# Layer 1 of a two-layer decoder trunk: v projected ahead of u, with v's norm, the memory head and the spatial product among u's matmuls, halved turns of the probabilities, and fixed tables for the splits

**Profiler page.** The page is one execution under the profiler, slowest core; times in us unless marked ns, Lnnn a source line. Parts: engine busy times, 40 slices in busy tenths (PEclk is TensorE's granted clock), DMA queues, the critical chain, the costliest instruction groups (busy, mean ns, idle before and its releaser), DMA issues.

```text
span 509.7 us, 7058 instructions; the slowest of 8 cores (504.0 to 509.7 us)
## 1 busy us (share of the span) xinstructions
PE 472.8 (93%) x2702; PEld 410.6 (81%) x2702; DVE 382.5 (75%) x492; ACT 309.9 (61%) x407; POOL 17.3 (3%) x14
## 2 busy tenths in 40 slices
PE   6799999999999999876999999998977999999993
PEld 3799888989889988755888888897856678888883
DVE  4585736664455526776999898999986899899985
ACT  3564553443334425555788777768865598878861
POOL 0000000000000000010000300020200000030000
PEclk9799999999999999998999999999997999999997
DMA  8998231223113203697999999999996559999951
GB/s 237 309 324 276 103 127 42 84 82 100 66 42 125 84 0 125 191 350 245 293 304 319 350 318 323 346 342 302 346 357 222 208 173 324 341 340 305 342 197 42
DMA packets 32021, 114.76 MB, mean 225 GB/s; under 512 B 3690, under 2 KB 4074, under 8 KB 31988
## 3 DMA queue, kind: packets, MB, share of 16 engines
q1 hardware_dynamic: 29672, 107.77, 64.3%
q10 hardware_dynamic: 2316, 6.55, 3.9%
HBM read 113.78 MB, written 0.52 MB: 224 GB/s over the span
## 4 chain that ended last, share of the span: by engine, by line
PE 78%; DVE 13%; issue 3%; ACT 3%; DMA 2%; SPq 0%; DVEq 0%; ACTq 0%
PE ps L459 23%; PE ps L460 23%; PE ps L461 23%; DVE low L441 4%; DMA raw<-xT 2%; PE ps L762 2%; PE ps L719 2%; PE ps L1002 1%; PE ps L466 1%; PE ps L660 1%; PE ps L659 1%; DVE K L559 1%; DVE Pr L692 1%; PE ps L801 1%; DVE PT L735 1%
## 5 line engine op out<-in xcount | busy, mean ns | idle before, releaser
L441 DVE TENSOR_TENSOR low<-raw,high 128x1024 fp32r<-128x1024 f32 x190 | 228.2, 1246 | 13.5 <-ACT high L436 11.8
L436 ACT ACTIVATE high<-raw 128x1024 fp32r<-128x1024 f32 x190 | 194.1, 1057 | 28.2 <-PE ps L461 26.2
L459 PE MATMUL ps<-high,rTh 128*128 128x512 f32 (+1 forms) x208 | 81.8, 393 | 3.7 <-DVE rTl L930 2.4
L461 PE MATMUL ps<-high,rTl 128*128 128x512 f32 (+1 forms) x208 | 80.3, 386 | 0.0
L460 PE MATMUL ps<-low,rTh 128*128 128x512 f32 (+1 forms) x208 | 80.2, 386 | 0.0
L459 PE MATMUL ps<-high,xTh 128*128 128x256 f32 (+1 forms) x208 | 62.3, 300 | 6.6 <-DVE low L441 3.3
L460 PE MATMUL ps<-low,xTh 128*128 128x256 f32 (+1 forms) x208 | 61.7, 297 | 0.0
L461 PE MATMUL ps<-high,xTl 128*128 128x256 f32 (+1 forms) x208 | 61.6, 296 | 0.0
L459 PEld LDWEIGHTS ps<-high,rTh 128*128 128x128 f32 x208 | 39.1, 188 | 12.5 <-DVE rTl L930 3.1
L459 PEld LDWEIGHTS ps<-high,xTh 128*128 128x128 f32 x208 | 41.0, 197 | 8.5 <-DVE low L441 4.2
L461 PEld LDWEIGHTS ps<-high,rTl 128*128 128x128 f32 x208 | 39.1, 188 | 8.1
(11 more groups left out here) (126 smaller groups left out, 725.3 us busy)
## 6 DMA issues: line engine op xcount, KB each, us to landing
raw<-w SPq DMA_DIRECT2D x190, 512.0 KB, 11.7
B<-bias ACTq DMA_DIRECT2D x12, 512.0 KB, 3.3
raw<-xT SPq DMA_DIRECT2D x8, 512.0 KB, 13.2
raw<-memT SPq DMA_DIRECT2D x4, 512.0 KB, 10.7
wsT<-wsT SPq DMA_DIRECT2D x1, 768.0 KB, 17.3
X<-x SPq DMA_DIRECT2D x1, 512.0 KB, 8.9
out<-X SPq DMA_DIRECT2D x2, 256.0 KB, 2.1
folds<-folds ACTq DMA_DIRECT2D x1, 96.0 KB, 7.4
```

The source lines that it names most:

```text
L436: nc.scalar.activation(high, raws[RAW_SLOT[u]][:, :], ACT.Copy).then_inc(sem("unit_high"), 1)
L441: nc.vector.tensor_tensor(low, raws[RAW_SLOT[u]][:, :], high.bitcast(F32), ALU.subtract).then_inc(sem("unit_low"), 1)
L459: nc.tensor.matmul(dst, xh, wh, start=first, stop=False)
L461: return nc.tensor.matmul(dst, xl, wh, start=False, stop=last)
```

**Timings so far.**

- Time, median of 2 runs: 509.19 us (509.13 to 509.26)
- Time of the profiled execution: 511.54 us
- Span of the core in the page (core 3, the slowest): 509.7 us
- Spans of the eight cores: 504.0 to 509.7 us
- Mean granted TensorE clock, core 3: 0.974
- Busy, core 3: PE, DVE, ACT: 472.8, 382.5, 309.9 us
- Bytes moved by DMA: 114.76 MB, mean 225 GB/s

**Task.**

```python
def causal_chunk_sgu(u, v, ln_g, ln_b, w_s, b_s):
    v = layer_norm(v, ln_g, ln_b)
    vc = v.reshape(B, S // CHUNK, CHUNK, N_SGU_GROUPS, SGU_GROUP_DIM)
    ws = w_s * jnp.tril(jnp.ones((CHUNK, CHUNK), w_s.dtype))
    mixed = jnp.einsum('gts,bnsgc->bntgc', ws, vc) + b_s.T[None, None, :, :, None]
    return u * mixed.reshape(B, S, SGU_WIDTH)
...
        mk, mv = jnp.split(mem @ w_mem_kv[i], 2, axis=-1)
        if i % 2 == 0:
            q, k, v, qm = jnp.split(x @ a_w_in[j], [DIL_WIDTH, 2 * DIL_WIDTH, 3 * DIL_WIDTH], axis=-1)
            mix = dilated_attention(q, k, v)
        else:
            u, v, qm = jnp.split(x @ b_w_in[j], [SGU_WIDTH, 2 * SGU_WIDTH], axis=-1)
            mix = causal_chunk_sgu(jax.nn.gelu(u), jax.nn.gelu(v), sgu_ln_g[j], sgu_ln_b[j], sgu_w_s[j], sgu_b_s[j])
        mo = memory_attention(qm, mk, mv)
        y = jnp.concatenate([mix, mo], axis=-1) @ w_out[i]
        x = layer_norm(DN_ALPHA * x + y, ln_mix_g[i], ln_mix_b[i])
        f = (jax.nn.silu(x @ w_gate[i]) * (x @ w_up[i])) @ w_down[i]
        x = layer_norm(DN_ALPHA * x + f, ln_ffn_g[i], ln_ffn_b[i])
```

**Modification.**

1. In layer 1 the group order becomes qm with a third of v, the rest of v (now group 1), two thirds of u (group 2), the last third of u (group 3). Groups 1 and 2 are computed in halves. The memory head's scores stand between the halves of group 1, v's norm, the exponentials and the turn of the probabilities around and between the halves of group 2, and the spatial product, the memory head and the first turn of the gated product ahead of group 3. The second gate and the second turn come later, the turn just ahead of the last two output tiles. The two dummy matmuls (`keep_awake(2, 7)`) are dropped, and a small GELU is run behind the square root on ACT.
2. The turn of every head's probabilities, 8 transposes, is signalled in two halves, and ACT and DVE take each half by itself.
3. The four raw buffers that share memory with the values of heads 4 to 7 are free after head 7, no longer after head 11.
4. The greedy rule is replaced by two tables that say, for each step, how many units ACT and DVE split ahead of it and behind it; the two engines have separate tables.

```diff
--- before.py
+++ after.py
@@ -61,7 +61,8 @@
     return units
 
 
-B_UNITS = (4, 2, 4, 4)
+B_UNITS = (4, 4, 4, 2)
+B_HALVED = (1, 2)
 OUT_ORDER = (6, 7, 0, 1, 2, 3, 4, 5)
 TAIL = 2
 
@@ -102,8 +103,9 @@
           ("wo", 0, 2), ("wo", 0, 3), ("A", 10), ("T", 11), ("wo", 0, 4), ("A", 11), ("F", 5), ("wo", 0, 5)]
     for L in range(2):
         if L:
-            s += [("b", 0, 0), ("b", 1, 0), ("qturn", 1), ("b", 2, 0), ("S", "m1"), ("b", 2, 1), ("b", 3, 0), ("T", "m1"), ("sgu",), ("A", "m1"),
-                  ("F", "m1"), ("wo", 1, 6), ("wo", 1, 7), ("sturn",)] + [("wo", 1, k) for k in OUT_ORDER[2:-TAIL]] + [("tail", 2)]
+            s += [("b", 0, 0), ("b", 1, 0), ("qturn", 1), ("S", "m1"), ("b", 1, 1), ("vnorm", 0), ("b", 2, 0), ("vnorm", 1), ("b", 2, 1),
+                  ("T", "m1"), ("sgu",), ("A", "m1"), ("sturn", 0), ("b", 3, 0), ("gate",), ("F", "m1"), ("wo", 1, 6), ("wo", 1, 7)]
+            s += [("wo", 1, k) for k in OUT_ORDER[2:-TAIL]] + [("sturn", 1), ("tail", 2)]
 
         s += [("norm", 2 * L)] + ([("mk", 1, t) for t in range(2)] if L == 0 else [])
         s += [("xturn", 2 * L), ("g", L, 0), ("u", L, 0)]
@@ -153,7 +155,7 @@
...
@@ -214,56 +216,50 @@
...
-AHEAD = 13
-SPLITS = [[] for _ in STEPS]
-
-
-def free_at(u):
-
-    if UNITS[u][0] == "x":
-        return 0
-    if UNITS[u][0] == "mem":
-        return STEP_AT["T", NH - 1] + 1 if UNITS[u][1] else 0
-    before = PAIR_BEFORE[u]
-    if before is None:
-        return STEP_AT[LAST_KEYS] + 1 if PAIR_SLOT[u] >= FROM_X[1] else 0
-    step = STEPS[RELEASED[before]]
-    return RELEASED[before] + (before not in RELEASES or before == units_of(step)[-1] or step[0] == "tail")
-
-
-
-PACE = {"q": 4, "g": 4, "u": 4, "b": 3, "v": 2, "mk": 2, "mv": 2, "norm": 1, "xturn": 3, "k": 0, "hturn": 0, "tail": 0,
-        ("A", 10): 2, ("T", 11): 2, ("A", 11): 2, ("F", 5): 0, ("norm", 0): 5, ("xturn", 1): 4, ("b", 0): 6, ("b", 1): 0,
-        ("S", "m1"): 2, ("b", 3): 0, ("T", "m1"): 0, ("norm", 2): 0, ("xturn", 2): 5}
-
-
-def pace(step):
-    if step[0] in ("mk", "mv") and step[1]:
-        return 0
-    return PACE.get(step, PACE.get(step[:2], PACE.get(step[0], 1)))
-
-
-_latest, _next = {}, len(STEPS)
-for _u in reversed(range(len(UNITS))):
-    _latest[_u] = _next = min(_next, first_use(_u))
-_at = 0
-for _u in range(len(UNITS)):
-    _at = max(_at, first_use(_u) - (AHEAD if _at else 2), free_at(_u))
-    while 0 < _at < _latest[_u] and len(SPLITS[_at]) >= pace(STEPS[_at]):
-        _at += 1
-    assert _at <= _latest[_u], UNITS[_u]
-    SPLITS[_at].append(_u)
-
-
-
-_split_at = {u: i for i, units in enumerate(SPLITS) for u in units}
-_free = [0] * (RAW0 + RAW_K) + [STEP_AT[LAST_KEYS] + 1] * RAW_X + [STEP_AT["A", NH - 1] + 1] * RAW_V
+HIGHS_AT = (5, 1, 1, 0, 0, 1, 1, 1, 0, 3, 0, 0, 1, 1, 1, 0, 2, 1, 0, 1, 0, 0, 0, 5, 0, 0, 2, 0, 0, 0, 0, 1, 0, 0, 0, 0, 0,
...
+LOWS_AT = (5, 0, 1, 0, 1, 3, 0, 0, 0, 1, 2, 0, 0, 1, 2, 0, 2, 1, 0, 1, 0, 0, 0, 5, 0, 0, 2, 0, 0, 0, 0, 1, 0, 0, 0, 0, 0,
...
+
+def spread(counts):
+
+    at, u = [], 0
+    for n in counts:
+        at.append(range(u, u + n))
+        u += n
+    assert u == len(UNITS) and len(at) == 2 * len(STEPS)
+    return at
+
+
+HIGHS, LOWS = spread(HIGHS_AT), spread(LOWS_AT)
+_split_at = {u: i for i, units in enumerate(LOWS) for u in units}
+_free = [0] * (RAW0 + RAW_K) + [2 * STEP_AT[LAST_KEYS] + 2] * RAW_X + [2 * STEP_AT["A", 7] + 2] * RAW_V
...
@@ -408,7 +404,7 @@
         if RAW_BEFORE[u] is not None:
             sp.wait_ge(sem("unit_low"), RAW_BEFORE[u] + 1)
         elif RAW_SLOT[u] >= FROM_X[0] + RAW_X:
-            sp.wait_ge(sem("weighted"), HEAD_AT[NH - 1] + 1)
+            sp.wait_ge(sem("weighted"), HEAD_AT[7] + 1)
         elif RAW_SLOT[u] >= FROM_X[0]:
             sp.wait_ge(*group_done(LAST_KEYS))
         name = UNITS[u]
...
@@ -714,26 +710,31 @@
         i = HEAD_AT[h]
         pe.wait_ge(sem("scaled"), i + 1)
         if i:
-            pe.wait_ge(sem("turned_low"), i)
-        for t in range(KT):
-            mm = nc.tensor.transpose(bank(turn_bank(h), P, t * P), Pr[i % 2][:, t * P:t * P + P], ident[:, :])
-        mm.then_inc(sem("turned"), 1)
-
-    def turned_probs(h):
-        b = turn_bank(h)
-        return ps[:, 512 * b:512 * b + S].rearrange("p (t q) -> p t q", q=P)
+            pe.wait_ge(sem("turned_low"), 2 * i)
+        for j in range(2):
+            for t in range(4 * j, 4 * j + 4):
+                mm = nc.tensor.transpose(bank(turn_bank(h), P, t * P), Pr[i % 2][:, t * P:t * P + P], ident[:, :])
+            mm.then_inc(sem("turned"), 1)
+
+    def turned_probs(h, j):
+        return bank(turn_bank(h) + j).rearrange("p (t q) -> p t q", q=P)
+
+    def half(j):
+        return slice(4 * j, 4 * j + 4)
 
     def T_act(act, h):
         i = HEAD_AT[h]
-        act.wait_ge(sem("turned"), i + 1)
-        if i:
-            act.wait_ge(sem("weighted"), i)
-        nc.scalar.activation(PT[:, :, 0:P], turned_probs(h), ACT.Copy).then_inc(sem("turned_high"), 1)
+        for j in range(2):
+            act.wait_ge(sem("turned"), 2 * i + j + 1)
+            if i and j == 0:
+                act.wait_ge(sem("weighted"), i)
+            nc.scalar.activation(PT[:, half(j), 0:P], turned_probs(h, j), ACT.Copy).then_inc(sem("turned_high"), 1)
 
     def T_dve(dve, h):
-        dve.wait_ge(sem("turned_high"), HEAD_AT[h] + 1)
-        nc.vector.tensor_tensor(PT[:, :, P:2 * P], turned_probs(h), PT[:, :, 0:P].bitcast(F32),
-                                ALU.subtract).then_inc(sem("turned_low"), 1)
+        for j in range(2):
+            dve.wait_ge(sem("turned_high"), 2 * HEAD_AT[h] + j + 1)
+            nc.vector.tensor_tensor(PT[:, half(j), P:2 * P], turned_probs(h, j), PT[:, half(j), 0:P].bitcast(F32),
+                                    ALU.subtract).then_inc(sem("turned_low"), 1)
 
     def team(h):
         return h if is_mem(h) else h // 2
@@ -745,20 +746,24 @@
 
     def A_pe(pe, h):
         i, q = HEAD_AT[h], team(h)
-        pe.wait_ge(sem("turned_low"), i + 1)
+        pe.wait_ge(sem("turned_low"), 2 * i + 1)
         if TEAM_AT[q]:
             pe.wait_ge(sem("mix_low"), TEAM_AT[q])
         if is_mem(h):
             L = int(h == "m1")
             pe.wait_ge(*group_out(("mv", L, 1)))
             if L:
-                pe.wait_ge(sem("gelu"), 2)
+                pe.wait_ge(sem("gelu"), 1)
             for m in range(4):
+                if m == 2:
+                    pe.wait_ge(sem("turned_low"), 2 * i + 2)
                 for t in range(2):
                     mm = nc.tensor.matmul(out_slot(h, m), mV[:, t, m, :], PT[:, 2 * m + t, :], start=t == 0, stop=t == 1)
         else:
             pe.wait_ge(*group_out(("v", h // 4, KT - 1)))
             for t in range(KT):
+                if t == 4:
+                    pe.wait_ge(sem("turned_low"), 2 * i + 2)
                 mm = nc.tensor.matmul(out_slot(h, 0), Vs[h // 4 % 2][:, t, h % 4, :], PT[:, t, :], start=t == 0, stop=t == KT - 1)
         mm.then_inc(sem("weighted"), 1)
 
@@ -1028,52 +1033,60 @@
 
 
 
+    B_BANK = (0, 2, 3, 2)
+
     def b_pe(pe, n, h):
-        if n >= 2 and h == 0:
-            pe.wait_ge(*group_out(("mv", 1, n - 2)))
-        if n != 1:
-            rows_by_unit(pe, bank(n), b_units(n), 1, n == 0, range(4 * h, 4 * h + 4) if n == 2 else range(KT))
+        if n in B_HALVED and h == 0:
+            pe.wait_ge(*group_out(("mv", 1, n - 1)))
+        if n == 3:
+            pe.wait_ge(sem("gelu"), 2)
+        if n < 3:
+            rows_by_unit(pe, bank(B_BANK[n]), b_units(n), 1, n == 0, range(4 * h, 4 * h + 4) if n in B_HALVED else range(KT))
             return
         for k in range(KT):
-            u = UNIT_OF["b", 1, k // 4]
+            u = UNIT_OF["b", 3, k // 4]
             if k % 4 == 0:
                 unit_ready(pe, u)
-            mm = three(bank(1, M), rTh[:, k, :], rTl[:, k, :], *part(u, k % 4 * M, M), k == 0, k == KT - 1)
+            mm = three(bank(B_BANK[3], M), rTh[:, k, :], rTl[:, k, :], *part(u, k % 4 * M, M), k == 0, k == KT - 1)
             if k % 4 == 3:
                 used(mm)
 
     def b_used(n):
         return sem("unit_used"), RELEASES[b_units(n)[-1]]
 
-    B_ROWS = ((256, 512, 256), (0, 512, 256), (0, 0, 512), (0, 0, 512))
+    B_ROWS = ((256, 512, 256), (0, 0, 512), (0, 0, 512), (0, 512, 256))
 
     def b_act(act, n, h):
-        if (n, h) == (2, 0):
+        if n in B_HALVED and h == 0:
             return
         act.wait_ge(*b_used(n))
...
-        if n == 2:
+        nc.scalar.activation((vg if n < 2 else ug)[:, to:to + w], bank(B_BANK[n], w, c), ACT.Gelu_apprx_tanh).then_inc(sem("gelu"), 1)
+
+    def vnorm_act(act, i):
+        if i == 0:
             exp_act(act, "m1")
-            act.wait_ge(sem("moments_v"), 1)
-            nc.scalar.activation(std[:, :], mv[:, 1:2], ACT.Sqrt, bias=eps[:, 0:1]).then_inc(sem("root_v"), 1)
-
-    def b_dve(dve, n, h):
-
-        if (n, h) != (2, 1):
             return
-        for j, after in ((2, 1), (0, 3), (1, 3)):
```

(151 more changed lines are left out.)

**Forecast.** TensorE carries the span (472.8 of 509.7 us busy), its gains limited by nearly full VectorE. Savings of 6 us in layer 1's mixer and 2.5 us in layer 0's attention gave 509.2 - 8.5, about 501 us (494 to 508, 8 of 10 cases).

**Effect.** Change in run time: -0.25%.

The changed kernel takes 508.96 us (median of 43 executions) against 510.72 us of the kernel before (42 executions). The ratio is 0.9975 with a 95% interval from 0.9963 to 0.9987: 1.3 us faster, not 8. The page after is of core 2 (span 504.5 us); the profiled execution took 506.44 us.

The account below looks back on a forecast made before the run.

Parts of the forecast that it names:

- The step on the mixer's waits and its slow clock: Layer 1's mixer: dummy matmuls, three TensorE waits and a slow clock cost 9.3 us; u's matmuls placed there save 6 us.
- The step that took VectorE's idle time (5.4 us) as the room for the gain: Layer 1's mixer: VectorE is idle only 5.4 us in 20 us, so 6 us of the 9.3 us are booked.
- The step on the end of layer 0's attention: From 200 to 240 us TensorE idles 9.35 us; halved turns, moved splits and four earlier buffers save 2.5 us.
- The step that the tables are neutral where the order is not changed: Layer 0's network: the sum, 8.5 us from mixer and attention, holds no term for it.
- The strongest other way: Mixer gain becomes waits for low parts in group 2 and output tiles, count tables stall engines: about 511 us, no separate chance.

**Why the prediction was wrong: the mixer's closed waits opened elsewhere, and the tables took from the network.**

The main cause, outright: the reordered mixer of layer 1 gave nothing. It was forecast to save 6 us and takes 52.3 us instead of 51.6 (the old one, put back into the changed kernel, took 51.5 us, and 52.2 us on another chip). With the old mixer put back into the changed kernel the time was 0.9965 of the kernel before (0.9944 to 0.9985), against 0.9975 (0.9963 to 0.9987) with the new one. What gain there is comes from layer 0's attention (4.2 us) and from ahead of it (1.9 us, in one profile of each), and part of that is given back in the network behind it, which became 2.3 us longer.

**The step on the mixer's waits and its slow clock (9.3 us to be had).** The prediction counted two dummy matmuls, three waits of TensorE and a slow clock as lost in the old mixer, 9.3 us together, and booked 6 us for putting u's matmuls there. The single terms were read rightly, but not all of them closed. The dummy matmuls are gone (1.9 us) and the wait of the fold fell from 2.4 to 0.8 us. The wait for the scaled probabilities went from 1.3 to 1.7 us, and that of the output tiles for the turned gated product stayed at 1.2 us. The slow clock, put at 2.5 us, gave back much less, as the busy time below says. And the sum asked for no new waits. The whole mixer in the kernel before (core 0, from its first projection matmul to its last output tile; us, then TensorE, weight loads, VectorE, ScalarE and GpSimd busy, granted clock, DMA share, GB/s):

```profile
346.90:398.30 51.40, 44.14 (x237) 36.68 (x238) 45.18 (x63) 37.54 (x53) 3.55 (x2) 0.93 0.91 301
```

and in the changed kernel (core 3):

```profile
343.20:395.30 52.10, 41.66 (x233) 35.11 (x234) 47.08 (x65) 38.05 (x55) 3.97 (x2) 0.97 0.91 295
```

TensorE is busy 2.5 us less and idle 3.2 us more (52.10 - 41.66 = 10.4 us against 7.3 us). Of the 2.5 us the dummies are 1.9, so about 0.6 us is left for the clock, by this estimate. The new idle time, from the waits of TensorE in the same stretch of the changed kernel:

```profile
PE ps L647 <- DVE Ql L605: 2.6, 1, 2.6
PE ps L1140 <- DVE mixed L1117: 2.1, 1, 2.1
PE ps L716 <- DVE Pr L688: 1.7, 1, 1.7
...
PE ps L455 <- DVE mixTl L1155: 1.2, 1, 1.2
...
PE ps L806 <- DVE heads_T L792: 0.8, 1, 0.8
```

where the kernel before (core 0) has for the low query

```profile
PE ps L651 <- DVE Ql L609: 0.2, 1, 0.2
```

Closed are 1.9 + 1.6 + 0.6 = 4.1 us, opened 2.4 + 2.1 + 0.4 = 4.9 us, and the mixer of these two cores is 0.7 us longer.

Before, the first half of a projection group stood between the turn of the memory query and its scores, and hid that ScalarE and VectorE split the query; the new order puts the scores right behind the turn. And the first turn of the gated product now stands ahead of the last group of u, and waits for VectorE.

**The step that took VectorE's idle time (5.4 us) as the room for the gain.** Idle time in one stretch says little where the queue is in order and nearly full. VectorE's work around the query (changed kernel, core 3; start, us, engine, line, operation, idle before and its releaser):

```profile
351.14 1.75 DVE L596 TENSOR_TENSOR wsT<-wsT,tril 128x1536 f32<-128x1536 f32 x1
354.57 0.88 DVE L605 TENSOR_TENSOR Ql<-ps,Qhh 64x256 fp32r<-64x256 f32 x2 [1.68 <-ACT Qhh L588]
355.48 5.43 DVE L437 TENSOR_TENSOR low<-raw,high 128x1024 fp32r<-128x1024 f32 x3
```

The same operations stand in nearly the same order before, and so the time from the turn of the query to the turn of the probabilities hardly moved: 16.7 us before, 15.8 us after, though TensorE has six projection units of matmuls between them in the new order and eight, and the dummies, in the old. When the scores were put one step later and one low part was made in the 1.68 us of idle time ahead of Ql, TensorE's 2.6 us wait went away, but the interval shrank only to 14.6 us, by about the 1.2 us of that one operation, and TensorE waited for low parts of weights instead (3.1 us). The mixer became 1.1 us shorter, not 2.6. So the chain of VectorE and ScalarE sets this stretch, and the new order of TensorE, which leaves VectorE's order nearly as it is, shortened it by 0.9 us.

**The step on the end of layer 0's attention (2.5 us booked).** Halved turns of the probabilities, splits at other places and four weight buffers given out four heads earlier were to shorten it. The direction was right, the size too small: the stretch from the first turn of probabilities to the turn of x is 4.2 us shorter (156.6 to 152.4). With the turns whole again it takes 154.3 us, so the halves give 1.4 to 1.9 us. The early buffers bring nothing: given out late as before, the stretch is 1.5 us shorter still (151.4 against 152.9 us on the same chip), and the kernel takes 0.9929 of the kernel before, where the changed one takes 0.9998. Most of that difference is not in the stretch: attention and network together are only 0.5 us shorter (256.8 against 257.3 us), and the rest, about 3 us, is that no core is late in the four executions with late buffers. Why is open. What is left over of the attention's gain, over 2 us, was not run alone; by exclusion it belongs to the places of the splits. The DMA gains no time by the early buffers: its share falls to 0.53 from 235 to 250 us, and is 0.97 there with late buffers.

**The step that the tables are neutral where the order is not changed.** The sum had no term for layer 0's network. It takes 102.8 us instead of 100.5. With its splits alone at their old places it took 100.5 us again, and the whole kernel 0.9938 (0.9920 to 0.9956), about 1.9 us less than the changed one. On a chip with a granted clock of 0.91 no such gain shows (112.9 us of network with either, in two kernels that also differ in mixer and buffers).

**The strongest other way** was that the mixer's gain turns into waits for low parts of weights and tables by count make engines wait, at about 511 us. That the gain turns into other waits is what happened, but in other places: ahead of the memory's scores and of the first turn of the gated product (4.7 us), while the waits for low parts of weights are 0.7 us in the changed mixer (core 3) and 1.1 us in the old one (core 0). What it left out, the gain in the attention and ahead of it, kept the time below 511 us.

**Slowest core.** The sum was made for one core. Over the executions for which each core's span is known, the median core gained about 2.3 us (505.2 to 502.9 us), but the slowest of the eight stands 3.5 to 4.1 us above the median in the changed kernel and 1.5 to 1.9 us in the kernel before. So about 2 us of the median core's gain do not reach the metric. Why the spread is larger is open. It is 2.4 to 3.9 us in the other kernels with early buffers on these chips, and 1.0 us in the four executions of the one with late buffers. In two of the profiles (changed, second chip, and before) the slowest core had waited 3.9 and 3.3 us for a low part of the input x in its first 25 us; the slowest cores of the kernel with whole turns and of that with the scores one step later had no such wait.

**What to carry to other kernels.**

When a wait of the busiest engine is filled by moving work forward, write down what that work had been hiding in its old place: here the projection matmuls hid the split of the query (2.6 us), and the last group hid the gate (2.1 us). Where a second engine's in-order queue is 90% full, take the chain of that engine from input to output and ask whether the change shortens it; where its order stayed, as here, the stretch became only 0.9 us shorter. Tables of placements over the whole program change stages that the change is not about, so each stage needs a term in the sum, and putting one stage's entries back is the quickest test.

**What the runs showed of the hardware.**

VectorE's low part of a unit takes 1.22 us, and 2.18 us where GpSimd broadcasts the norm's gains at the same time. In the changed kernel (core 3), VectorE's three low parts from 355.48 us, shown above, take 5.43 us; three others in the same mixer take 3.49 us. The second of the first three by itself, and the three others:

```profile
356.62 2.18 DVE L437 TENSOR_TENSOR low<-raw,high 128x1024 fp32r<-128x1024 f32 x1
...
375.56 3.49 DVE L437 TENSOR_TENSOR low<-raw,high 128x1024 fp32r<-128x1024 f32 x3
```

GpSimd's two broadcasts stand in the same microseconds:

```profile
356.00 3.97 POOL L901 PARTITION_BROADCAST gb<-gb  x2 [25.96 <-DMA gb<-ln_mix_b]
```

That is 1.9 us on the engine that sets the mixer's time. It is no part of the change: in the kernel before (core 0) four low parts stand beside the same broadcasts and take 5.65 us, about 1.0 us more than four others would. The Trainium skill's page "SBUF — State Buffer", section "SBUF: two separate sides", says that VectorE operations with two inputs in SBUF and GpSimd operations that read SBUF take one shared pair of ports as a lock, each for its whole length, and that the other waits. The low part has both inputs in SBUF and the broadcast reads SBUF, and the trace agrees so far as that two of the three low parts take 0.95 us more each; it does not tell a lock from a shared rate. No kernel was run with the broadcast elsewhere.

The chips differ more than the kernels do: one whose cores were granted 0.91 to 0.93 of the clock took 534.94 us for the kernel before, where the others took 508.8 to 510.7 us. In the changed kernel with the four buffers given out late, layer 0's network takes 112.9 us there (102.6 us at a clock of 0.98), while the attention is as short as on the other chip (151.7 and 151.4 us).
